# The order of three token tiles in the recurrent part of a hybrid decoder

## The edit

The short tile (number 2) is worked first, then tiles 0 and 1. The generators of TensorE, VectorE and ScalarE take the tiles in that order; `lvl`, which counts the events of earlier tiles, and the counts `g` now go by a tile's place in the order instead of its number. The chain over the chunks, the attention and the transposes ahead of the tiles are as they were.

```diff
-        def lvl(per_tile, l, i):
-
-            return (2 * per_tile[0] + per_tile[1]) * l + per_tile[0] * i
+        def lvl(per_tile, l, k):
+
+            return (2 * per_tile[0] + per_tile[1]) * l + (per_tile[1] + per_tile[0] * (k - 1) if k else 0)
...
         LVM, LVA, LVD = (11, 8), (6, 5), (5, 3)
         HALVES = 6
+        TILE_ORDER = (2, 0, 1)
...
             def rwkv_levels(l, i):
                 t0, n = TILES[i]
-                g = 3 * l + i
-                at = lvl(LVM, l, i)
+                g = 3 * l + TILE_ORDER.index(i)
+                at = lvl(LVM, l, TILE_ORDER.index(i))
...
             def matrices(l, i):
                 t0, n = TILES[i]
-                g = 3 * l + i
-                lm, la, ld = lvl(LVM, l, i), lvl(LVA, l, i), lvl(LVD, l, i)
+                g = 3 * l + TILE_ORDER.index(i)
+                lm, la, ld = (lvl(x, l, TILE_ORDER.index(i)) for x in (LVM, LVA, LVD))
...
-                if i:
+                if i != TILE_ORDER[0]:
...
             def rwkv(l):
                 token_rows(l)
                 yield
-                for i in range(3):
+                for i in TILE_ORDER:
                     yield from matrices(l, i)
                 yield from chain(l)
                 yield from outputs(l)
```

More of the change, by code:

```diff
@@ L986, in matrices @@
                 yield
-                lm, ld = lvl(LVM, l, i), lvl(LVD, l, i)
+                lm, ld = (lvl(x, l, TILE_ORDER.index(i)) for x in (LVM, LVD))
                 def add_to_q(need, have):
```

## The computation

```python
def rwkv7_time_mix(hx, ...):            # the recurrent head group: 4 heads of 64
    ...
    def step(S, inp):
        r_t, w_t, k_t, v_t, a_t, b_t = inp
        sa = jnp.einsum('bhvk,bhk->bhv', S, a_t)
        S = S * w_t[:, :, None, :] + sa[..., None] * b_t[:, :, None, :] + v_t[..., None] * k_t[:, :, None, :]
        return S, jnp.einsum('bhvk,bhk->bhv', S, r_t)
    _, y = lax.scan(step, S0, xs)       # over all tokens
    ...

for i in range(DEPTH):
    proj = rms_norm(h, mix_norm_g[i], NORM_EPS) @ w_in[i]
    o_a = rwkv7_time_mix(p_a, ...)      # p_a, p_b, p_c: columns of proj
    o_b = diff_attention(p_b, ...)
    o_c = short_conv(p_c, ...)
    h = h + jnp.concatenate([o_a, o_b, o_c], axis=-1) @ w_out[i]
    h = h + ffn(rms_norm(h, ffn_norm_g[i], NORM_EPS))
```

## The kernel as it stood

| | |
|---|---|
| median of 3 runs | 1593.51 us (1592.14 to 1593.93) |
| the profiled execution, its own time | 1592.99 us |
| its span in the profile | 1590.0 us |
| busy share of the span: TensorE (PE), VectorE (DVE), ScalarE (ACT), GpSimd (POOL) | 95%, 68%, 53%, 3% |
| mean granted clock of TensorE, as a share of 2.4 GHz | 0.948 |

### Its profile

How to read it: one execution, slowest core, us unless ns; L and a number is a source line. 1 busy time by engine, 2 the same in 40 slices (tenths; PEclk the granted TensorE clock), 3 DMA queues, 4 the chain that set the end, 5 groups by cost and what they waited for, 6 DMA issues and landing times.

```text
span 1590.0 us, 27529 instructions
## 1 busy us (share of the span) xinstructions
PE 1504.7 (95%) x11029; PEld 1356.9 (85%) x11029; DVE 1076.3 (68%) x1249; ACT 846.4 (53%) x913; POOL 49.5 (3%) x43
## 2 busy tenths in 40 slices
PE   6998888999998998898999999999999999999998
PEld 4987667999998987577997989979889799897996
DVE  4565633544435655523788888888888888888887
ACT  3443312343324452312676776767767767677675
POOL 1004000000000031000000000000000000000000
PEclk9999759999999998668999999999999999999999
DMA  8440003655525420007899989989899898998993
GB/s 251 146 133 1 2 1 113 209 182 167 178 86 157 146 80 1 1 1 222 255 370 286 357 315 348 384 289 349 323 348 375 296 348 335 325 364 308 348 391 110
DMA packets 273981, 353.87 MB, mean 223 GB/s; under 512 B 6936, under 2 KB 247920, under 8 KB 273792
## 3 DMA queue, kind: packets, MB, share of 16 engines
q1 hardware_dynamic: 272096, 352.65, 66.2%
q10 hardware_dynamic: 1568, 0.34, 0.1%
q0 software_dynamic: 256, 0.01, 0.0%
HBM read 351.92 MB, written 1.05 MB: 222 GB/s over the span
## 4 chain that ended last, share of the span: by engine, by line
PE 85%; DVE 8%; ACT 4%; issue 2%; DMA 1%; DVEq 0%; SPq 0%; ACTq 0%
PE ps L1717 68%; PE ps L1358 5%; PE ps L1439 2%; PE ps L1403 1%; PE ps L1882 1%; DVE w_lo L1153 1%; PE ps L1369 1%; PE ps L1665 1%; ACT arena L689 1%; DVE hnT L869 1%; PE ps L1895 1%; ACT wp_hi L564 1%; DVE stat L1106 1%; DVE arena L958 1%; DMA arena<-in_x 1%
## 5 line engine op out<-in xcount | busy, mean ns | idle before, releaser
L1153 DVE TENSOR_TENSOR w_lo<-ring_small,w_hi 128x2048 fp32r<-128x2048 f32 x191 | 437.4, 2291 | 125.4 <-ACT w_hi L713 120.7
L713 ACT ACTIVATE w_hi<-ring_small 128x2048 fp32r<-128x2048 f32 x191 | 365.9, 1917 | 188.8 <-PE ps L1717 188.8
L1717 PE MATMUL ps<-w_hi,xm_hi 128*96 128x256 f32 x1408 | 401.3, 285 | 1.4 <-DVE hT L1341 1.3
L1717 PE MATMUL ps<-w_hi,xm_lo 128*96 128x256 f32 x1408 | 395.6, 281 | 0.0
L1717 PE MATMUL ps<-w_lo,xm_hi 128*96 128x256 f32 x1408 | 394.1, 280 | 0.0
L1153 DVE TENSOR_TENSOR w_lo<-arena,w_hi 128x2048 fp32r<-128x2048 f32 x109 | 249.9, 2292 | 50.8 <-ACT w_hi L713 46.6
L713 ACT ACTIVATE w_hi<-arena 128x2048 fp32r<-128x2048 f32 x109 | 209.7, 1924 | 99.3 <-PE ps L1717 99.3
L1717 PEld LDWEIGHTS ps<-w_hi,xm_hi 128*96 128x96 f32 x1408 | 229.0, 163 | 3.0 <-issue 3.0
L1717 PEld LDWEIGHTS ps<-w_hi,xm_lo 128*96 128x96 f32 x1408 | 229.3, 163 | 0.0
L1717 PEld LDWEIGHTS ps<-w_lo,xm_hi 128*96 128x96 f32 x1408 | 228.6, 162 | 0.0
L1717 PE MATMUL ps<-w_hi,hm_hi 128*96 128x512 f32 x352 | 139.3, 396 | 0.0
(11 more groups left out here) (263 smaller groups left out, 2263.9 us busy)
## 6 DMA issues: line engine op xcount, KB each, us to landing
ring_small<-in_moe_w_gate SPq DMA_DIRECT2D x58, 1024.0 KB, 8.1
ring_small<-in_moe_w_up SPq DMA_DIRECT2D x57, 1024.0 KB, 8.7
ring_small<-in_moe_w_down SPq DMA_DIRECT2D x48, 1024.0 KB, 7.4
arena<-in_moe_w_down SPq DMA_DIRECT2D x40, 1024.0 KB, 8.4
arena<-in_moe_w_up SPq DMA_DIRECT2D x32, 1024.0 KB, 9.8
arena<-in_moe_w_gate SPq DMA_DIRECT2D x32, 1024.0 KB, 9.5
ring_small<-in_w_in SPq DMA_DIRECT2D x24, 1024.0 KB, 5.5
ring_small<-in_ffn_w_gate SPq DMA_DIRECT2D x11, 1024.0 KB, 5.3
```

The lines of the kernel that those rows point to most:

```text
L713: act.activation(w_hi[:, g % PARTS, :], slot(slot_no), ACT.Copy).then_inc(S.hi_ready, 1)
L1153: dve.tensor_tensor(w_lo[:, g % PARTS, :], slot(slot_no), w_hi[:, g % PARTS, :], ALU.subtract).then_inc(S.lo_ready, 1)
L1717: ins = mm(out, lhs[a], rhs[b], start=first and k == 0, stop=last and k == 2)
```

## On the chip

Run time went up by 0.64%.

The changed kernel took 1604.12 us (median of 4 runs, 1601.47 to 1604.69) against 1593.72 us (4 runs, 1592.14 to 1595.16) of the kernel before: 10.4 us more, a ratio of 1.0064 with a 95% interval of 1.0052 to 1.0076. The profiled execution took 1604.37 us, its span is 1602.5 us, and the mean granted clock is 0.948, as before.

The account below looks back on a forecast made before the run. Short dependent steps of two interleaved lists, recurrent part and attention, were taken to bound the mixer, not transfers or large products. Terms -6 + 13 - 3 gave +4 us in layer 0, +5 in layer 1: 9 us, so 1602 us, range 1591 to 1609.

Parts of the forecast that it names:

- its main ground: Mixer: the number of steps per tile stays, so which attention steps each tile is paired with decides the change.
- a low clock in the thinner first place falls into the wait for GpSimd: First place, short tile: TensorE's low clock there is hidden by waiting for GpSimd's key-rotation product, so no cost was added.
- the 6 and 5 forecast: First place, short tile beside query and key norms: about 6 us come off in layer 0, 5 in layer 1.
- the third place: Long tile in the third place costs what the second costs now: 14 us more per layer, taken as 13.
- the clock in the recurrence: Denser products in the third place keep 2.4 GHz until the recurrence starts: an estimated 3 us back per layer.
- The other side: Clock stays at 2.4 GHz through the whole recurrence: some 10 us back per layer, 1588 us; chance of faster 0.15.

## Afterwards

### Why the prediction was right in its sum and wrong in its terms

The prediction said 1602 us, slower; measured were 1604.12 us, 10.4 us more than before. The direction and its main ground held, three of the terms did not, and their errors went in opposite directions: that the sum came within 2 us is in part luck. A place is here the stretch of the mixer in which the tile that is worked first, second or third has its steps.

- **The main cause of the loss.** The long tile that moved to the third place, beside the softmax, takes 9.9 us per layer more than the short one did there (26.7 against 16.8 us), and the short tile that moved to the first place, beside the norms of queries and keys, gives back only 3.4 us (37.65 to about 34.2). With 0.8 and 0.2 us more in the second place and 1.0 less behind the tiles that is 6.2 and 5.7 us per layer. That the tiles' partners among the attention's steps decide was right: with the short tile second, beside the softmax, it gave back 6.6 us in layer 0 instead of 3.5, and the kernel took 1599.36 us.

- **How much of it is the clock.** With 15 extra products per layer in gaps of TensorE, which hold its clock at 2.4 GHz over nearly all of the three places, the changed kernel took 1595.28 us, a ratio to the kernel before of 1.0017 (1.0008 to 1.0027) instead of 1.0064. Its stretches in layer 0 sum to 126.67 us instead of 130.59: 1.6 us less in the first place, 0.8 in the second, 1.5 in the third. So the extra products took back 3.9 of the 6.2 us of layer 0, and 3.1 of the 5.7 of layer 1. The 2.3 us that are left in layer 0 are the tiles' order with the clock held: 8.4 us more in the third place, 5.1 less in the first and 1.0 less behind the tiles. Not all of the low clock is new: the old order ran at half too, at 134 to 138 us in layer 0 (a head sum, one of the attention's groups of eight products, took 3.79 us) and through most of its short tile. Whether it would gain from products that fit its own gaps was not tried; 22 products that did not fit cost it 13 us (1607.30).

- **The step that failed: "a low clock in the thinner first place falls into the wait for GpSimd".** The prediction let GpSimd's product for the rotation of the keys end the first place's longest wait, and so put the low clock there at nothing. GpSimd's product was done at 138.56 us, but VectorE went on only at 140.69, released by the rotation on TensorE: on the way there a head sum and a rotation had taken 3.66 and 3.96 us at the low clock instead of 2.1. The first place gave back 3.5 and 3.4 us and not the 6 and 5 forecast, and the low clock went on into the second place (+0.8 and +0.2), a term that the sum did not have. The bound itself was real: with the 15 extra products, GpSimd's product is what ended that wait (4.28 us of idle time in front of VectorE's step), and the place gave back 5.1 us. In the kernel with 22 extra products, issuing GpSimd's product earlier shrank the place by 0.65 us, from 32.88 to 32.23.

- **A mis-sized term: the third place.** The prediction took 14 us as the difference of two places, 29.4 and 15.4 us, and used 13. The first was measured from a tile's first products on TensorE to the next tile's masks (VectorE's first products of a tile), the second from masks to the copy of `nv` near the tile's end, so the tail of a tile stood in one of them only. From masks to that copy on both sides, the trace of before has 174.70 - 150.16 = 24.5 and 194.22 - 178.74 = 15.5 us, a difference of 9; measured were 203.50 - 178.15 = 25.4 against 15.5, so 9.9. The premise, that a long tile costs in the third place what it cost in the second, held at the full clock: from first products to copy it took 174.70 - 149.40 = 25.3 us in the second place of before and 25.2 in the third with the 15 extra products.

- **A mis-sized term: the clock in the recurrence.** 3 us per layer were to come back, an estimate for which the prediction gave no rows; 1.0 came, behind the tiles. Inside the third place nothing was left to come back, as its price was taken from a place at the full clock (the granted clock of before is 1.00 from 148 to 180 us). The clock did outlast the tiles, as forecast, but it fell at about 208.5 us, some 5 us after the last tile's copy at 203.50, and the recurrence runs on to 244 us at 1.2 GHz. The other side, a clock that holds through the whole recurrence, did not come about.

The granted clock at 124 to 128 us is 0.50 in the changed kernel and 1.00 with the 15 extra products, the only difference between the two kernels. The Trainium skill, page "TensorE: Matmul & The Clock Gate", Part 1 on the HAM clock gate, says that the throttled clock is the default state and that activity releases it. The trace agrees as to the activity; that the low clock is the default, no run here shows.

The terms erred by +2.5 (first), +0.8 (second), -3.1 (third) and +2.0 us (recurrence) in layer 0, where +4 was forecast and +6.2 measured; a sum that is close does not vouch for its terms.

### What to carry to other kernels

Where two chains of short steps share the engines in lockstep, price a reordering place by place, with the same mark at both ends of every place. A smaller piece of work does not only shorten its own steps: it thins out TensorE, and a clock at half then lengthens the partner's products too (here 3.66 and 3.96 us instead of 2.1). So look at the granted clock of the place where the small piece goes, in the old order as well, and count the low clock as hidden only if what it slows ends before the other input of the same wait; extra products in the gaps show what the clock costs, if they are counted to fit. And set a profile beside the times of the other executions: with 22 products the profiled one took 1597.84 us and the other four 1607.07 to 1607.84.

### What the runs showed of the hardware that was not expected

- The clock fell while TensorE was far from idle: it was busy 3.12 and 2.33 of 4 us in the two stretches up to the first fall, at about 123.5 us, and its longest wait there was 1.67 us, ended by ScalarE and not by a transfer. Busy time alone does not tell when it falls: in the kernel before it stayed at 1.00 from 148 to 156 us with 2.42 and 2.95 of 4 us. What in the mixture of small products cost the clock is not shown.
- More extra products did not mean less time: 22 per layer 1607.15 us, 12 per layer 1598.94, 15 placed to cover one more gap 1595.28.
- In executions of one kernel the longer time came with the lower granted clock: with 12 extra products 1594.25 us at a mean granted clock of 0.963 and 1598.23 to 1599.39 at 0.959 to 0.960, with 22 products 1597.84 at 0.963 and 1607.07 to 1607.84 at 0.957 to 0.958.
